# mLSTM keys at the start of a fused encoder layer, attention's projections after them

## The edit

The mLSTM key tiles come first, then the mLSTM queries, attention's values, attention's keys and queries in strict turns, and the output gate. Four of the eight key tiles hold 512 columns with the contraction outermost, so that their products start as parts of x land; the first two are loaded in quarters. x of all 512 tokens is loaded at the start in pieces (4 MB); the 256 key tokens (2 MB) are loaded after the mLSTM keys, into the same room. The mLSTM heads' scores, weights and transposes run beside attention's values and keys, five tiles a head. The attention heads run from the output gate into the merge gates, one step in 2.5 tiles. The ring gains buffers at 104 and 112 KB from the mLSTM queries on, and at 152 and 160 KB from just before the mLSTM values on; one of the five `whi` buffers goes, and ScalarE splits three tiles ahead and not four.

```diff
-T_NAV = 0
+T_MLK = 0
+T_MLQ = T_MLK + 8
+T_NAV = T_MLQ + 8
 T_NAK = T_NAV + 8
-T_MLQ = T_NAK + 16
-T_MLK = T_MLQ + 8
-T_MLO = T_MLK + 8
+T_MLO = T_NAK + 16
...
+K_BANKS = (0, 1, 2, 3, 6, 7, 6, 7)
+K_AT = [T_MLK + n for n in (3, 3, 4, 4, 5, 5, 6, 7)]
+NA_STEPS = [T_MLO + 2 + 5 * n // 2 for n in range(PAIRS + 3)]
+ML_AT = T_NAV + 1
+ML_STEP = 5
...
-RAW_SLOTS = [(0, 0, 0), (8, 0, 0), (16, 0, 0), (24, 0, 0), (72, T_MLO + 4, T_MLO), (80, T_MLO + 4, T_MLO),
-             (96, T_MLO + 4, T_MLO), (168, T_BNA, T_MLV), (152, T_BNA + 1, T_MLV), (160, T_BNA + 2, T_MLV, T_BNA + 2),
-             (32, T_OUT + 2, T_BML + 1), (127, T_OUT + 4, T_BML + 1), (160, T_FFN + 10, T_FFN), (144, T_FFN + 11, T_FFN),
-             (104, T_FFN + 12, T_FFN), (136, T_FFN + 13, T_FFN + 3)]
-HI_SLOTS = [(48, 0, 0), (56, 0, 0), (64, 0, 0), (88, T_MLO + 3, T_MLO), (104, T_MLO + 4, T_MLO, T_FFN - 1)]
+RAW_SLOTS = [(0, 0, 0), (8, 0, 0), (16, 0, 0), (24, 0, 0), (104, T_MLQ + 4, T_MLQ), (112, T_MLQ + 5, T_MLQ),
+             (72, T_MLO + 4, T_MLO), (80, T_MLO + 5, T_MLO), (96, T_MLO + 6, T_MLO), (152, T_MLV - 2, NA_STEPS[-1] + 2),
+             (160, T_MLV - 1, NA_STEPS[-1] + 2, T_BML + 3), (168, T_BNA + 2, T_MLV), (32, T_OUT + 2, T_BML + 1),
+             (144, T_FFN + 1, T_OUT + 3), (160, T_FFN + 10, T_FFN), (136, T_FFN + 13, T_FFN + 3)]
+HI_SLOTS = [(48, 0, 0), (56, 0, 0), (64, 0, 0), (88, T_MLO + 3, T_MLO)]
...
+            def k_quarters(n):
 
                 for q in range(4):
                     k, x_piece = 4 * n + q, q if n == 0 else 4 + q // 2
+                    pe.wait_ge(s["xT_hi_done"], x_piece + 1)
                     pe.wait_ge(s["piece_hi_done"], k + 1)
+                    for b in range(4):
+                        mm(ps[:, b, :], part(whi, n, q, COLS, b * P, P), xT_hi[:, k, :], start=k == 0)
+                    pe.wait_ge(s["xT_lo_done"], x_piece + 1)
+                    for b in range(4):
+                        mm(ps[:, b, :], part(whi, n, q, COLS, b * P, P), xT_lo[:, k, :])
                     pe.wait_ge(s["piece_lo_done"], k + 1)
+                    for b in range(4):
+                        last = mm(ps[:, b, :], part(wlo, n, q, COLS, b * P, P), xT_hi[:, k, :])
+                last.then_inc(s["w_used"], 1)
...
+            pool.wait_ge(s["w_used"], T_MLK + 8)
+            for n in range(8):
+                pool.dma_start(xk_raw[:, 2 * n:2 * n + 2, :], xkey_d[:, 2 * n:2 * n + 2, :]).then_inc(xk_in[n], 16)
...
+            for n in range(T_MLK, T_MLK + 4):
+                k_quarters(n) if n in IN_QUARTERS else k_half(n)
+                then(n)
+            for j in range(4, 8):
+                if j >= 6:
+                    pe.wait_ge(s["k_conv"], j - 1)
+                standing(T_MLK + j, ps[:, K_BANKS[j], :], xT_hi, xT_lo)
+                then(T_MLK + j)
```

More of the change, by code:

```diff
@@ L68 @@
 T_FFN = T_OUT + 16
[L70 to L76, removed]
+NAK_TILES = [T_NAK + 2 * n for n in range(8)]
+NAQ_TILES = [T_NAK + 2 * n + 1 for n in range(8)]
+K_BANKS = (0, 1, 2, 3, 6, 7, 6, 7)
[3 more added lines that the diff above has]
+ML_STEP = 5
 FF_GATE, FF_CENTRE, FF_GELU, FF_VAL = 2, 3, 6, 5
@@ L301, in build_program @@
         k_cv = sb("k_cv", [P, S], 36)
-        k_sig = sb("k_sig", [P, S], 32)
+        k_sig = sb("k_sig", [P, S], 190)
         mlmask = sb("mlmask_s", [T, 2, S], 156)
         wml = [sb(f"wml{i}", [T, 2, S], 160 + 4 * i) for i in range(2)]
-        a_tok = sb("a_tok", [T, S], 127)
-        aT_hi = sb("aT_hi", [P, KT, ML_H * T], 112, F32R)
-        aT_lo = sb("aT_lo", [P, KT, ML_H * T], 117, F32R)
+        a_tok = sb("a_tok", [T, S], 152)
+        aT_hi = sb("aT_hi", [P, KT, ML_H * T], 126, F32R)
+        aT_lo = sb("aT_lo", [P, KT, ML_H * T], 131, F32R)
         o_sig = sb("o_sig", [T, W_BR], 32)
[L309 to L314, removed]
+        g_sig = sb("g_sig", [T, 2 * D], 136)
+        x_tok = [sb(f"x_tok{i}", [P, KT, P], at) for i, at in enumerate((178, 180, 182, 184, 186, 188))]
+        xs_hi = [sb(f"xs_hi{i}", [P, KT, P], 190 + 2 * i, F32R) for i in range(2)]
+        xs_lo = [sb(f"xs_lo{i}", [P, KT, P], 194 + 2 * i, F32R) for i in range(2)]
+        ax_hi = [sb(f"ax_hi{i}", [P, ML_H * T], 121 + 1.25 * i, F32R) for i in range(2)]
+        ax_lo = [sb(f"ax_lo{i}", [P, ML_H * T], 123.5 + 1.25 * i, F32R) for i in range(2)]
         h_tok = sb("h_tok", [T, W_BR], 129)
@@ L342, in sem @@
             return ctx.enter_context(nc.semaphore(name))
[L344 removed]
+        xk_in = [sem(f"xk_in{i}") for i in range(8)]
         raw_in = [sem(f"raw_in{i}") for i in range(len(RAW_SLOTS))]
[L347 removed]
+        xT_in = raw_in[4:4 + len(XT_PIECES)]
         piece_in = [sem(f"piece_in{i}") for i in range(6)]
[L350 removed]
+        bias_in, wml_in = xk_in[0:4], xk_in[4:6]
         xtok_in = [sem(f"xtok_in{i}") for i in range(len(x_tok))]
         s = {n: sem(n) for n in """w_hi_done w_lo_done w_used par_in x80_in x96_in x96_hi_done x96_lo_done x80_hi_done x80_lo_done
[L353 removed]
+            xk_hi_done xk_lo_done xT_hi_done xT_lo_done wg_hi_done wg_lo_done q_tok_done q_tr q_conv_a q_conv q_sig_done q_done
             nv_done nk_done nq_tok_done nq_tr nq_done zeros_done g_ps g_parts_done g_sum g16_done g_rows neg_fx log_fx rows_done a_out f_tr f_tok_done
@@ L381, in _, with x_tokens @@
         def _(sp):
-            def x_keys(n):
-                first, count = XK_PIECES[n]
-                sp.dma_start(xk_raw[:, first:first + count, :], xkey_d[:, first:first + count, :]).then_inc(xk_in[n], 16)
+            def x_tokens(n):
+                first, count = XT_PIECES[n]
+                sp.dma_start(xT_raw[:, first:first + count, :], xT_d[:, first:first + count, :]).then_inc(xT_in[n], 16)
             for n, (slot, _, free) in enumerate(RAW_PLAN):
                 if n in (2, 3):
-                    x_keys(4 + n)
+                    x_tokens(4 + n)
                 if free:
@@ L406, in _ @@
         def _(pool):
-            pool.wait_ge(s["w_hi_done"], 1)
-            pool.dma_start(x80_raw[:, :, :], xrunT_d).then_inc(s["x80_in"], 16)
+            pool.wait_ge(s["xT_hi_done"], 2)
             for tile, src in PAR:
                 pool.dma_start(full(tile), src).then_inc(s["par_in"], 16)
-            for n in range(8):
-                pool.wait_ge(s["w_used"], T_NAK - 2 + n)
-                pool.dma_start(xT_raw[:, 2 * n:2 * n + 2, :], xT_d[:, 2 * n:2 * n + 2, :]).then_inc(xT_in[n], 16)
+            pool.wait_ge(s["w_used"], T_MLK + 2)
             pool.dma_start(x96_raw[:, :, :], xwide_d).then_inc(s["x96_in"], 16)
+            pool.dma_start(x80_raw[:, :, :], xrunT_d).then_inc(s["x80_in"], 16)
             pool.wait_ge(s["g16_done"], 1)
@@ L422, in _ @@
             pool.dma_start(a_dram.ap(), li[:, :, :].rearrange("h d s -> h (d s)")).then_inc(s["a_out"], 16)
[L423 to L426, removed]
+            pool.wait_ge(s["w_used"], T_MLK + 8)
+            for n in range(8):
+                pool.dma_start(xk_raw[:, 2 * n:2 * n + 2, :], xkey_d[:, 2 * n:2 * n + 2, :]).then_inc(xk_in[n], 16)
             pool.wait_ge(s["a_out"], 16)
-            pool.wait_ge(s["p_tr"], PAIRS)
+            pool.wait_ge(s["f_done"], 1)
             pool.dma_start(mlmask[:, :, :], mlmask_d).then_inc(s["par_in"], 16)
+            pool.wait_ge(s["xk_hi_done"], 8)
             for h in range(ML_H):
@@ L434, in _ @@
                 pool.dma_start(full(wml[h % 2]).rearrange("t d s -> t (d s)"), src).then_inc(wml_in[h % 2], 16)
-            pool.wait_ge(s["qk_ps"], ML_H)
+            pool.wait_ge(s["a_done"], ML_H)
+            for pr in range(PAIRS):
+                if pr >= 4:
+                    pool.wait_ge(s["s_read"], pr - 3)
+                pool.dma_start(full(bias[pr % 4]).rearrange("t h k -> t (h k)"), bias_d[pr]).then_inc(bias_in[pr % 4], 16)
+            pool.wait_ge(s["pv_ps"], PAIRS)
             for k in range(KB):
@@ L451, in hi @@
                 (slot, before, _), (own, _, free) = RAW_PLAN[n], HI_PLAN[n]
-                act.wait_ge(raw_in[slot], 16 * (before + 1 + (raw_in[slot] in xk_in)))
+                act.wait_ge(raw_in[slot], 16 * (before + 1 + (raw_in[slot] in xT_in)))
                 if free:
@@ L541, in k_centre @@
             def k_centre(j):
-                product(T_MLK + j)
+                product(T_MLK + max(j, 3))
                 if j:
                     act.wait_ge(s["k_done"], j)
-                nc.scalar.activation(k_cv[:, :], ps[:, j % 2, :], ACT.Identity, scale=mlpar[:, 8 + j, 1:2],
+                nc.scalar.activation(k_cv[:, :], ps[:, K_BANKS[j], :], ACT.Identity, scale=mlpar[:, 8 + j, 1:2],
                                      bias=mlpar[:, 8 + j, 3:4]).then_inc(s["k_conv_a"], 1)
@@ L675, in put @@
                 after.setdefault(int(2 * n), []).append((f, args))
-            put(3, x80)
-            put(4, gate_weights)
+            put(1, gate_weights)
+            put(T_MLK + 3, gate_parts)
+            for j in range(8):
+                put(K_AT[j], k_centre, j)
```

(187 more changed lines are left out.)

113 lines of the change are left out of this document (44 added, 69 removed).

## The program it belongs to

```python
hproj = x @ w_in                      # [512, 2048] @ [2048, 11280]
na_qkv, ml_q, ml_k, ml_v, ml_o, ml_gates, merge_g = split(hproj)
y_na = neighborhood_attention(q, k, v, rpb)          # 16 heads x 64, window 8 x 16 in an 8 x 64 grid
    # softmax(q k / 8 + bias) v
y_ml = mlstm_branch(ml_q, ml_k, ml_v, ml_o, ml_gates, conv_w, conv_b, ...)   # 4 heads x 256, both directions
    # q, k = silu(dwconv3(...)); (q k) * decay weights, normalised, times v; norm; * sigmoid(o)
mixed = sigmoid(g_na) * (y_na @ w_branch_na) + sigmoid(g_ml) * (y_ml @ w_branch_ml)
x = layer_norm(ALPHA * x + mixed @ w_out)
a = gelu(dwconv3(x @ w_up_gate)) * (x @ w_up_val)    # 2048 -> 5504
x = layer_norm(ALPHA * x + a @ w_down)
```

## Where the time went without the edit

| | before |
|---|---|
| time, median of 3 (lowest to highest) | 963.27 us (954.06 to 990.47) |
| the profiled execution, its own time | 955.81 us |
| its span | 954.2 us (cores 941.0 to 954.2) |
| PE busy | 841.5 us, 88% |
| DVE busy | 542.5 us, 57% |
| ACT busy | 463.3 us, 49% |
| DMA | 278.73 MB, mean 292 GB/s |
| granted TensorE clock, core 1 | 0.973 |

### One profiled run, no edit

How to read it: one execution, slowest core, us unless ns; L and a number is a source line. 1 busy time by engine, 2 the same in 40 slices (tenths; PEclk the granted TensorE clock), 3 DMA queues, 4 the chain that set the end, 5 groups by cost and what they waited for, 6 DMA issues and landing times.

```text
span 954.2 us, 11801 instructions; the slowest of 8 cores (941.0 to 954.2 us)
## 1 busy us (share of the span) xinstructions
PE 841.5 (88%) x4067; PEld 528.7 (55%) x4067; DVE 542.5 (57%) x589; ACT 463.3 (49%) x486; POOL 30.9 (3%) x62
## 2 busy tenths in 40 slices
PE   6998989999999999889999969998787688787785
PEld 4787965777765555589756645444333234243252
DVE  4645676476568989787799866414224233234132
ACT  4644665435657888775676645413314223223131
POOL 0210000010000001010000000000000000000000
PEclk9899999999999999999999979999999998999998
DMA  9879689143169999999699999999999999999993
GB/s 245 270 258 318 240 288 299 66 124 109 51 214 343 325 336 342 348 338 326 247 320 340 341 347 338 340 336 347 340 345 343 336 344 342 341 335 344 328 348 144
DMA packets 44121, 278.73 MB, mean 292 GB/s; under 512 B 5436, under 2 KB 6524, under 8 KB 13392
## 3 DMA queue, kind: packets, MB, share of 16 engines
q1 hardware_dynamic: 39600, 263.73, 81.6%
q0 software_dynamic: 4464, 14.25, 4.9%
HBM read 277.39 MB, written 0.54 MB: 291 GB/s over the span
## 4 chain that ended last, share of the span: by engine, by line
PE 38%; DMA 29%; SPq 19%; DVE 5%; issue 5%; ACT 4%; ACTq 0%; DVEq 0%
PE ps L1180 37%; DMA raw<-w 29%; SPq L399 18%; DVE wlo L782 3%; ACT whi L447 3%; PE ps L1183 1%; SPq L396 1%; ACT wml L584 0%; SPq L384 0%; ACT L584 0%; ACT yT L771 0%; DVE st L1012 0%; DVE mixed L998 0%; DVE wml L909 0%; DVE x L1010 0%
## 5 line engine op out<-in xcount | busy, mean ns | idle before, releaser
L782 DVE TENSOR_TENSOR wlo<-raw,whi 128x2048 fp32r<-128x2048 f32 (+2 forms) x170 | 372.4, 2201 | 197.0 <-ACT whi L447 195.3
L447 ACT ACTIVATE whi<-raw 128x2048 fp32r<-128x2048 f32 (+2 forms) x170 | 312.0, 1842 | 231.6 <-DMA raw<-w 218.2
L1180 PE MATMUL ps<-raw,h_prod 128*64 128x512 f32 x344 | 84.5, 610 | 31.4 <-DMA raw<-w 31.4
L1180 PE MATMUL ps<-whi,x1T_hi 128*80 128x512 f32 (+1 forms) x176 | 74.2, 421 | 26.2 <-ACT whi L447 24.0
L1180 PE MATMUL ps<-whi,x_hi 128*80 128x512 f32 (+1 forms) x224 | 90.2, 403 | 6.2 <-ACT whi L447 6.2
L1180 PE MATMUL ps<-whi,x_lo 128*80 128x512 f32 (+1 forms) x224 | 88.0, 393 | 0.0
L1180 PE MATMUL ps<-raw,x_own 128*64 128x512 f32 (+1 forms) x352 | 80.1, 590 | 3.6 <-DMA raw<-w 3.6
L1180 PE MATMUL ps<-whi,x1T_lo 128*80 128x512 f32 (+1 forms) x176 | 72.9, 414 | 0.0
L1180 PEld LDWEIGHTS ps<-raw,h_prod 128*64 128x64 f32 x344 | 24.9, 137 | 81.4 <-issue 80.8
L1180 PE MATMUL ps<-wlo,x_hi 128*80 128x512 f32 (+1 forms) x224 | 61.5, 396 | 8.7 <-DVE wlo L782 8.6
L1180 PEld LDWEIGHTS ps<-whi,x1T_hi 128*80 128x80 f32 x176 | 28.2, 160 | 51.6 <-issue 40.6
(11 more groups left out here) (238 smaller groups left out, 1202.5 us busy)
## 6 DMA issues: line engine op xcount, KB each, us to landing
raw<-w SPq DMA_DIRECT2D x239, 1024.0 KB, 18.1
raw<-w SPq DMA_DIRECT2D x8, 768.0 KB, 30.9
raw<-w SPq DMA_DIRECT2D x16, 256.0 KB, 10.5
xT_raw<-xT POOLq DMA_DIRECT2D x8, 512.0 KB, 11.3
x_tok<-xtok POOLq DMA_DIRECT2D x16, 256.0 KB, 9.2
bias<-bias POOLq DMA_DIRECT2D x8, 160.0 KB, 4.4
wml<-a_dram POOLq DMA_DIRECT2D x4, 320.0 KB, 6.9
xk_raw<-xkey SPq DMA_DIRECT2D x2, 512.0 KB, 12.4
```

What stands on the lines that cost most here:

```text
L447: copy = lambda o, i, **kw: nc.scalar.activation(o, i, ACT.Copy, **kw)
L782: return tt(o, i, high.bitcast(F32), ALU.subtract)
L1180: return nc.tensor.matmul(o, a, b, start=start, stop=stop, skip_group_check=True)
```

## On the chip

Slower: a run takes 6.4% more time than it did.

| | before | after |
|---|---|---|
| time, median | 958.66 us (951.35 to 990.47, 4 executions) | 1017.32 us (1015.26 to 1018.68, 4) |
| ratio after to before | | 1.0637, interval 1.0548 to 1.0726 |
| profiled span, slowest core | 954.2 us | 1013.7 us |
| PE busy | 841.5 us | 854.8 us |
| DVE, ACT busy | 542.5, 463.3 us | 543.3, 455.1 us |

The account below looks back on a forecast made before the run. Weight transfers were taken to bound the kernel from 480 us on, and mostly TensorE before 408 us. From 955.8 us, 15 of idle TensorE and 6.2 of stream lead came off: 934.6, predicted as 934 us, between 918 and 952.

Parts of the forecast that it names:

- What sets the end: From 480 us on the transfers run full at 338 GB/s; the total falls only by what the stream gains before.
- Of the other 22 I expect 15 to go: Before 408 us, 15 of 22 us of idle TensorE go: about 10 in the merge gates, 5 earlier.
- The deeper ring: Two more buffers let the weight stream enter the full stretch two tiles further ahead, 2 x 1.05 MB or 6.2 us.
- The slow side that was named: Merge gates: attention's chain holds TensorE 3 us at each of 11 steps, fewer whi buffers delay splits: 977 us; chance 0.10.

## Looking back

### Why the prediction was wrong

The forecast was 934 us, a gain of 21 us, with a range of 918 to 952; the change cost 59, to 1017 us. Point by point:

- **What sets the end** was right. The forecast said that the late part of the kernel is bound by the weight transfers, so that only what the stream of weights gains or loses early counts. Against the kernel before, the stream was 44.6 us behind at its 119th MB, 56.5 us at its 137th and then between 56 and 60 us to its last, and the span is 59.5 us longer.
- **"Of the other 22 I expect 15 to go"** is the step that failed. The forecast took TensorE's idle time before the merge gates' end, 30.1 us, less 8 at the start, as waits for weights that a better mix of wide and thin tiles would fill. The idle time became 66.6 us, and TensorE's busy time grew by 13.5 us for as many instructions, at a mean granted clock of 0.94 for 0.99 over that stretch. The balance of busy times was looked at, and the order in which each engine issues its work was not.
- **The main cause of the outcome is a lost lead of ScalarE over VectorE, and the second is the placement of two gate steps.** ScalarE makes the rounded part of a weight tile (whi) and VectorE the rest (wlo) from it. The change took one of five whi buffers and let ScalarE split three tiles ahead and not four, with VectorE at three as well. At eight exchanges of attention (VectorE's maximum, ScalarE's exponential) ScalarE then waited 39.7 us in all, some 5 us each, for a maximum queued behind a wlo that needed ScalarE's own newest whi, and TensorE waited up to 4.8 us for the next whi. Giving ScalarE the whi buffer and the fourth tile back, for one raw buffer, and changing nothing else took 26.4 us off (1017.3 to 991.0 us); having VectorE one tile nearer, with no buffer, took 23.3 us off; and the kernel before with four whi buffers and three tiles lost 30.8 us by itself. The Trainium skill, "TensorE: Matmul & The Clock Gate", in the section on the array's architectural detail, calls ScalarE and VectorE strict first-in first-out; the traces agree, as in the 4.9 us for which an exponential stood waiting no whi of 1.9 us ran ahead of it.
- **The gate steps.** The prediction did not see that the gate products now stood before their weights could be split (10.5 us of TensorE) and the forget gates' transposes before their chain was done (13.5 us). With both put off by a few tiles, and nothing else, the kernel took 995.7 us, 21.6 us less. Behind such a wait TensorE also runs at the lower of its two clocks for a while: key products of 512 columns, begun every 0.23 us before the wait (2.4 GHz), followed each other every 0.43 us (1.2 GHz) after it.
- **The two are nearly all that made it slower.** With both mended, the kernel got 48.6 us back, and it then took 968.7 us, a ratio of 1.006 (1.0012 to 1.0108) to the kernel before.
- **The expected gain was not there either.** With both faults mended, core 1 reaches the mLSTM values at 412.4 us against 408.2 before, with 31.9 us idle against 30.1. TensorE's waits for whi and wlo fell from 26.9 us up to 408 us before to 16.3 us up to 412 us, but waits for attention's transposed queries (4.0 us), the key convolution (3.5 us) and attention's transposed weights (3.4 us) came in their place. The forecast had written 15 us for this, and nothing came. That a yet better placement could bring it was not tried.
- **The deeper ring** was priced at 6.2 us for two tiles of lead of the weight stream. With both faults mended core 1 takes 76.7 us from the mLSTM values to the mLSTM branch, against 76.8 us before, and from there to the end 472.2 us against 469.2 us. In the change as it was made, with both extra raw buffers, it takes 553.7 us from the mLSTM values to the end, against 546.0 us before, the loss at the branch norm included. None of the 6.2 us shows in either. Why was not tested; from the output gate on, the kernel with both faults mended has only one of the two buffers.
- **The slow side that was named**, with a chance of 0.10, was attention's chain through VectorE and ScalarE and one whi buffer fewer, at 977 us. It had the two parts of the main cause, and its 11 steps of 3 us, 33 us, are not far from the 26.4 us that came back; those bring 934.6 to 967.6 us, and the last 9.4 us to 977 had no price of their own. It did not have what ties the two parts together, that both engines now stood three tiles ahead, nor the loss in the key stage, and 977 us is still 40 us short of what was measured.

### What to carry to other kernels

Where two engines split a tile in turns and also pass small results to each other, keep the first at least one tile ahead of its partner where the engine that uses the tiles waits for the splits: the lead, with its buffer, was worth 26 to 31 us here, and it can be had without memory by holding the second engine back (23 us). Beside wide tiles it was not needed: with both two tiles ahead there, in the kernel before, ScalarE waited 12.3 us in eight steps and TensorE stayed full. When work is moved to an earlier place in the order, list for each moved step what each engine has in front of it there, not only whether the sum of busy times fits; two waits of 24.0 us together, in a stage bound by TensorE, cost 21.6 us here, with the slower clock behind them.

### What the hardware showed that was not expected

- Two neighbouring cores can have a lower clock than the rest through the key stage. In the profile of the kernel with both faults mended, core 7 has a granted clock of 0.81 from 24 to 120 us in each 24 us, with TensorE busy without a gap, and core 6 has 0.80 from 48 to 144 us; cores 0 to 5 have 0.95 or 0.96 there. In the profile of the kernel before all eight have 1.00 from 48 to 144 us. The pairs are not peculiar to the new order all the same: in 3 of the 12 executions of the kernel before that ran beside the experiments, one pair of neighbouring cores has 0.938 to 0.947 over the whole span. In which stage they had it no trace shows. Two of the lines of core 7:

```profile
48.00:72.00 24.00, 24.00 (x93) 16.54 (x92) 3.79 (x3) 3.11 (x4) 0.00 (x0) 0.81 0.28 88
72.00:96.00 24.00, 24.00 (x89) 18.68 (x89) 16.26 (x18) 10.60 (x13) 2.02 (x4) 0.81 0.15 46
```

  It shows in the time: cores 6 and 7 reach the mLSTM values at 421 and 422 us, the other six between 407 and 413. Executions whose lowest core clock was 0.959 or more took 960.6 to 964.0 us, and the other five, whose lowest was 0.932 to 0.940, took 968.7 to 977.8 us. The six executions of the kernel before with no core below 0.959 took 956.8 to 964.5 us, with a median of 958.0 us against 961.9 us for the four here. The Trainium skill, "TensorE: Matmul & The Clock Gate", Part 1 on the clock gate, states a peak-current limiter that takes a whole die to 13/16, which is 0.8125. The level agrees with the 0.81 here; the extent does not, as two cores of the die had it and the other two did not. What sets it off was not tested.
- A smaller reserve can be faster: VectorE's look-ahead cut from three tiles to two took 23.3 us off the changed kernel, although TensorE then waited 9.2 us for wlo and not 3.4 us.
